# A one-core decoder step: opening rebuilt, key norm and state loads moved, two norms in quarters

### Which function is being tuned?

```python
xn = rmsnorm(h, norm1_w)
P = xn @ w_in                                  # 30 tiles of 128 columns and the two gates
prev_first = shift_prev @ w_in[:, :RW_COLS]    # the shift state is not normalised
yA, wkv = rwkv7_branch(rw_cur, rw_prev, wkv0)  # branch one: 8 heads of 64
#   kk = l2norm(k * rw_k_k)                    # the key norm
yB, conv, gdn = gdn_branch(qkv, z, a, b, ...)  # branch two: 4 heads of 128
#   o = rmsnorm(o, gdn_norm_w) * silu(z)       # the output norm
merged = sigmoid(gA) * (yA @ w_oA) + sigmoid(gB) * (yB @ w_oB)
h = (h + merged @ w_o)[:, n_meta:]
h = h + hier_moe(rmsnorm(h, norm2_w))          # 32 experts, 2 for each token
y = rmsnorm(h, norm_f_w)                       # the last norm
```

### Which lines change?

In the opening, `xT` comes in two halves, the eight columns of `norm1` ahead of the rest of `par`, and both weight tiles ahead of that rest. PE first runs 13 matmuls on ones whose result nobody reads. The sums of squares are made for four quarters of 80 columns in four strips of 32 rows, so the root and the reciprocal work on 80 columns; DVE lays the quarters out on a diagonal mask and one matmul with `sel_q` spreads them back over 128 rows. Tiles 0 and 1 run on `xw`, the input times `norm1` without the division by the root, and DVE's `evict_scaled` multiplies by `rs` while it takes them out of PSUM. `xnT` is written meanwhile, for tile 2 on.

In branch one, tile 8 and `wab` stand ahead of the spreading of the key norm. The states come in four pieces, one behind each of weight tiles 20 to 23.

In branch two, each chunk's outputs are squared as they leave PSUM, and multiplied by `gdn_norm` and `z` at once (`gate_outputs`). The sums are made in quarters of 72 columns, the reciprocal works on 72 columns, one DVE instruction lays them out by the new constant `quarter`, and four matmuls with `row_g` spread them. `yB` is released head by head. The first three tiles of branch two's output weights come through `oa_ring`; the other five stay in `ob_all`.

In the end, the last combine uses all eight banks, `acc` is squared and summed tile by tile, the norm is made in quarters of 72 columns and read from PSUM, and y is stored by four DMAs. What is computed stays the same.

```diff
+at_start = yA.rearrange("p t m -> p (t m)")
+ones_at_start, eps_at_start = at_start[:, 0:P], at_start[:, P:P + 1]
+sel_q, mask_q, rs_q, rs_diag = (at_start[:, lo:hi] for lo, hi in ((300, 428), (432, 752), (752, 752 + QN), (832, 1152)))
+xw = BK.rearrange("p t c x s -> p (t c x s)").rearrange("p (k n) -> p k n", k=KD)
...
-    sp.dma_start(xT[:, :, :], dram["xT"]).then_inc(S["ld_x"], 16)
-    sp.dma_start(par[:, :], dram["par"]).then_inc(S["ld_par"], 16)
+    sp.dma_start(xT[:, 0:4, :], dram["xT"][:, 0:4, :]).then_inc(S["ld_x"], 16)
+    sp.dma_start(par[:, 0:KD], dram["par"][:, 0:KD]).then_inc(S["ld_norm1"], 16)
+    sp.dma_start(xT[:, 4:, :], dram["xT"][:, 4:, :]).then_inc(S["ld_x1"], 16)
     for k in range(2):
         sp.dma_start(w_ring[k], dram["w_in"][k]).then_inc(S[f"ld_w{k}"], 16)
+    sp.dma_start(par[:, KD:], dram["par"][:, KD:]).then_inc(S["ld_par"], 16)
     sp.dma_start(cst[:, :], dram["cst"]).then_inc(S["ld_cst"], 16)
...
-            sp.dma_start(oa_ring[i % 3], dram["w_oab"][i][:, 0]).then_inc(S[f"ld_oa{i % 3}"], 16)
+            sp.dma_start(oa_ring[i % 3], dram["w_oab"][i % KD][:, i // KD]).then_inc(S[f"ld_oa{i % 3}"], 16)
...
-    for par_, rows_ in halves:
-        sp.dma_start(SW[rows_, :, :, par_ * C:par_ * C + C], dram["wkv_in"][rows_]).then_inc(S["ld_sw"], 16)
-    load_in(20, GB_T + 2)
+    for piece in range(4):
+        load_in(20 + piece, 21 + piece)
+        par_, b = piece % 2, piece // 2 * 4
+        rows_ = halves[par_][1]
+        sp.dma_start(SW[rows_, b:b + 4, :, par_ * C:par_ * C + C], dram["wkv_in"][rows_, b:b + 4]).then_inc(S["ld_sw"], 16)
+    load_in(24, GB_T + 2)
...
+    load_oa(3, KD + OB_RING)
...
-    sp.dma_start(ob_all.rearrange("p i k c -> p i (k c)"), dram["w_oab"][:, :, 1].rearrange("i p k c -> p i (k c)"))\
+    sp.dma_start(ob_all[:, OB_RING:].rearrange("p i k c -> p i (k c)"), dram["w_oab"][OB_RING:, :, 1].rearrange("i p k c -> p i (k c)"))\
...
-    sp.wait_ge(S["y_ready"], 1)
-    sp.dma_start(dram["y"], acc).then_inc(S["stores"], 16)
-    sp.wait_ge(S["stores"], 16 * 8)
+    for k in range(0, KD, 2):
+        sp.wait_ge(S["out_ready"], 2 + k // 2)
+        sp.dma_start(dram["y"][:, k:k + 2], acc[:, k:k + 2]).then_inc(S["stores"], 16)
...
+    for _ in range(13):
+        mm(bk(5, P), ones_at_start, ones_at_start, start=True, stop=True)
     for k in range(KD):
-        last = mm(bk(7, N), ones_at_start, t_sq[:, k, :], start=(k == 0), stop=(k == KD - 1))
+        if k % 4 == 0:
+            pe.wait_ge(S["rms_sq"], k // 4 + 1)
+        for q in range(4):
+            last = mm(bank[6][groups[q], 0:QN], ones_at_start[:, 0:B32], t_sq[:, k, quarters[q]],
+                      start=(k == 0), stop=(k == KD - 1))
...
+                    pe.wait_ge(S["xw"], k + 2 + k // 4)
...
-                last = mm(bk(n % 2, N), w_ring[n % 2][:, k, :], xnT[:, k, :], start=(k == 0), stop=(k == KD - 1))
+                last = mm(bk(n % 2, N), w_ring[n % 2][:, k, :], (xw if n < 2 else xnT)[:, k, :],
+                          start=(k == 0), stop=(k == KD - 1))
...
-    project(0, 4)
+    project(0, 1)
+    pe.wait_ge(S["rms_root"], 2)
+    mm(bk(7, N), sel_q, rs_diag, start=True, stop=True).then_inc(S["rms_mm"], 1)
+    project(1, 4)
...
-    project(7, 8)
+    project(7, 9)
...
-    project(8, 9)
...
     for h in range(HG):
-        last = mm(bank[3][groups[h], 0:M], sum_g[:, 0, :], sqg_o[:, h, :], start=True, stop=True)
+        for q in range(4):
+            last = mm(bank[3][groups[q], 0:QM], sum_g[h], sqg_o[:, h, QM * q:QM * q + QM], start=(h == 0), stop=(h == HG - 1))
...
     for h in range(HG):
-        mm(bk(4 + h, M), spread_g[groups[h], 0, :], srow[groups[h], 0:M], start=True, stop=True).then_inc(S["head_spread"], 1)
...
+        mm(bk(4 + h, M), row_g[:, h, :], o_diag, start=True, stop=True).then_inc(S["head_spread"], 1)
...
+        if i < OB_RING:
+            n = KD + i
+            pe.wait_ge(S[f"ld_oa{n % 3}"], 16 * (n // 3) + 16)
+            weights = oa_ring[n % 3]
+        else:
+            pe.wait_ge(S["ld_ob"], 16)
+            weights = ob_all[:, i]
         for k in range(T4):
-            last = mm(bk(2 + i % 2, M), ob_all[:, i, k, :], yB[:, k, :], start=(k == 0), stop=(k == T4 - 1))
+            if i == 0:
+                pe.wait_ge(S["yB"], k + 1)
+            last = mm(bk(2 + i % 2, M), weights[:, k, :], yB[:, k, :], start=(k == 0), stop=(k == T4 - 1))
         last.then_inc(S["ob_mm"], 1)
...
-        combine(E // 2, E // 2 + 1)
+        for j in range(KD):
+            mm(bk(j, M), ye[:, j * P:j * P + P], selT[:, 0:M], start=True, stop=True).then_inc(S["sp_comb"], 1)
...
     for k in range(KD):
-        last = mm(bk(7, M), K("ones"), xt2[:, k, 0:M], start=(k == 0), stop=(k == KD - 1))
+        pe.wait_ge(S["rms_sq"], 3 + KD + k)
+        for q in range(4):
+            last = mm(bank[0][groups[q], 0:QM], K("ones")[:, 0:B32], y_sq[:, k, QM * q:QM * q + QM], start=(k == 0), stop=(k == KD - 1))
...
+    pe.wait_ge(S["rms_root"], 5)
+    mm(bk(1, M), spread_g[:, 0, :], row_tmp[:, 0:M], start=True, stop=True).then_inc(S["rms_mm"], 1)
...
-    A(t_sq, xT[:, :, :], ACT.Square).then_inc(S["rms_sq"], 1)
+    act.sem_inc(S["psum_free"], 2)
+    for half, ld in enumerate(("ld_x", "ld_x1")):
+        act.wait_ge(S[ld], 16)
+        k = slice(4 * half, 4 * half + 4)
+        A(t_sq[:, k], xT[:, k, :], ACT.Square).then_inc(S["rms_sq"], 1)
+    nc.scalar.preload_act_table(ACT.Sqrt)
...
+    A(rs_q, bk(6, QN), ACT.Sqrt, bias=eps_at_start, scale=1.0 / D).then_inc(S["rms_root"], 1)
...
-    evict(0, 2)
...
+        lo = max(c * C, COL_S)
+        ins = A(sqg_o[:, :, lo - COL_S:c * C + C - COL_S], bk(7, HG, C)[:, :, lo - c * C:], ACT.Square)
+        if c == NC - 1:
+            ins.then_inc(S["head_sq"], 1)
...
-    act.wait_ge(S["o_sb"], NC)
-    A(sqg_o, oT[:, :, COL_S:], ACT.Square).then_inc(S["head_sq"], 1)
...
+    A(srow[:, 0:QM], bk(3, QM), ACT.Sqrt, bias=K("eps"), scale=1.0 / P).then_inc(S["head_root"], 1)
...
-    A(xt2[:, :, 0:M], acc, ACT.Square).then_inc(S["rms_sq"], 1)
...
+    nc.scalar.preload_act_table(ACT.Sqrt)
+    for j in range(KD):
+        act.wait_ge(S["moe_done"], j + 1)
+        A(y_sq[:, j, :], acc[:, j, :], ACT.Square).then_inc(S["rms_sq"], 1)
...
+    A(rs[:, 0:QM], bk(0, QM), ACT.Sqrt, bias=K("eps"), scale=1.0 / D).then_inc(S["rms_root"], 1)
...
+    dve.wait_ge(S["ld_norm1"], 16)
+    for half, ld in enumerate(("ld_x", "ld_x1")):
+        dve.wait_ge(S[ld], 16)
+        k = slice(4 * half, 4 * half + 4)
+        CP(xw[:, k, 0:NSEQ], xT[:, k, 0:NSEQ]).then_inc(S["xw"], 1)
+        for k in range(4 * half, 4 * half + 4):
+            TS(xw[:, k, NSEQ:], xT[:, k, NSEQ:], W("norm1")[:, k:k + 1], None, ALU.mult).then_inc(S["xw"], 1)
+    CP(xnT[:, :, 0:NSEQ], xT[:, :, 0:NSEQ])
+    dve.wait_ge(S["rms_root"], 1)
+    step(V.reciprocal(rs_q, rs_q))
+    step(V.memset(rs_q[0:B32, 0:NSEQ], 1.0))
+    TT(rs_diag.rearrange("p (q n) -> p q n", q=4), mask_q.rearrange("p (q n) -> p q n", q=4), over(rs_q, 4), ALU.mult)\
+        .then_inc(S["rms_root"], 1)
+
+    def evict_scaled(n):
+
+        dve.wait_ge(S["proj_done"], n + 1)
+        TT(proj[:, n, :], bk(n, N), rs[:, :], ALU.mult).then_inc(S["psum_free"], 1)
+
+    dve.wait_ge(S["rms_mm"], 2)
+    step(CP(rs[:, :], bk(7, N)))
+    evict_scaled(0)
+    for k in range(KD):
+        TT(xnT[:, k, NSEQ:], xw[:, k, NSEQ:], rs[:, NSEQ:], ALU.mult).then_inc(S["xn"], 1)
+    evict_scaled(1)
     dve.wait_ge(S["ld_par"], 16)
-    dve.wait_ge(S["rms_root"], 1)
...
-    step(V.reciprocal(rs[:, :], rs[:, :]))
-    CP(xnT[:, :, 0:NSEQ], xT[:, :, 0:NSEQ])
-    for k in range(KD):
-        STT(xnT[:, k, NSEQ:], xT[:, k, NSEQ:], W("norm1")[:, k:k + 1], rs[:, NSEQ:], ALU.mult, ALU.mult)\
-            .then_inc(S["xn"], 1)
...
+    def gate_outputs(c):
+
+        lo = max(c * C, COL_S)
+        dve.wait_ge(S["z_done"], 1)
+        dve.wait_ge(S["o_sb"], c + 1)
+        STT(yB[:, :, lo - COL_S:c * C + C - COL_S], oT[:, :, lo:c * C + C], W("gdn_norm"),
+            proj[:, RW_T + QKV_T:, lo:c * C + C], ALU.mult, ALU.mult).then_inc(S["o_gated"], 1)
...
+        if c:
+            gate_outputs(c - 1)
+    gate_outputs(NC - 1)
     dve.wait_ge(S["head_root"], 4)
-    V.reciprocal(srow[:, 0:M], srow[:, 0:M]).then_inc(S["head_inv"], 1)
-    dve.wait_ge(S["z_done"], 1)
+    step(V.reciprocal(srow[:, 0:QM], srow[:, 0:QM]))
+    TT(o_diag.rearrange("p (q n) -> p q n", q=4), spread(K("quarter"), QM), over(srow[:, 0:QM], 4), ALU.mult)\
+        .then_inc(S["head_inv"], 1)
     for h in range(HG):
         dve.wait_ge(S["head_spread"], 2 * T4 + 8 + h + 1)
-        o = oT[:, h, COL_S:]
-        step(STT(o, o, W("gdn_norm"), bk(4 + h, M), ALU.mult, ALU.mult))
-    TT(yB[:, :, :], oT[:, :, COL_S:], proj[:, RW_T + QKV_T:, COL_S:], ALU.mult).then_inc(S["yB"], 1)
+        if h == 0:
+            dve.wait_ge(S["o_gated"], NC)
+        TT(yB[:, h, :], yB[:, h, :], bk(4 + h, M), ALU.mult).then_inc(S["yB"], 1)
...
-        add(E // 2)
...
```

(12 more changed lines are left out.)

101 lines of the change are left out of this document (48 added, 53 removed).

### Where does the old version spend its time?

One profiled execution on the slowest core, in us unless ns is written; L12 is line 12 of the kernel. 1 busy time (PEld: TensorE's weight loads), 2 busy tenths in 40 slices (PEclk: granted clock), 3 DMA queues, 4 the chain that ended last, 5 costly groups with the idle time before them and its releaser, 6 DMA issues.

```text
span 1022.0 us, 13216 instructions
## 1 busy us (share of the span) xinstructions
PE 935.8 (92%) x5370; PEld 564.7 (55%) x5370; DVE 377.9 (37%) x818; ACT 180.3 (18%) x351; POOL 39.0 (4%) x89
## 2 busy tenths in 40 slices
PE   4979989989989699699689999999999999999994
PEld 2646757777567467477454555544455554445552
DVE  2265699646568435431510222211122220112223
ACT  2332001225431111101211111110111111011111
POOL 0000322400020000000000000000000000000000
PEclk8989999979889789799789999999999999999998
DMA  4322263202514131576129999999999999999931
GB/s 200 103 62 83 65 144 112 87 17 52 181 42 124 53 108 32 212 313 219 49 116 413 418 419 428 416 419 417 415 417 417 430 416 418 417 417 415 426 156 48
DMA packets 34965, 247.66 MB, mean 242 GB/s; under 512 B 11632, under 2 KB 12784, under 8 KB 22000
## 3 DMA queue, kind: packets, MB, share of 16 engines
q1 hardware_dynamic: 34928, 247.14, 61.6%
HBM read 242.21 MB, written 4.92 MB: 242 GB/s over the span
## 4 chain that ended last, share of the span: by engine, by line
PE 84%; DVE 8%; DMA 3%; ACT 3%; issue 1%; SPq 0%; DVEq 0%; ACTq 0%
PE bank L988 33%; PE bank L514 12%; PE bank L975 6%; PE bank L1023 6%; PE bank L523 3%; PE bank L898 3%; PE bank L888 2%; PE bank L818 2%; PE bank L979 1%; PE bank L660 1%; DVE sb_arena L1500 1%; DVE sb_arena L1497 1%; DMA sb_arena<-w_in 1%; PE bank L1006 1%; DMA sb_arena<-w_oab 1%
## 5 line engine op out<-in xcount | busy, mean ns | idle before, releaser
L988 PE MATMUL bank<-sb_arena 128*64 128x512 f32 x1536 | 333.9, 593 | 2.4 <-ACT sb_arena L1285 1.4
L988 PEld LDWEIGHTS bank<-sb_arena 128*64 128x64 f32 x1536 | 110.7, 136 | 213.5 <-issue 213.5
L514 PE MATMUL bank<-sb_arena 128*128 128x320 f32 x480 | 138.8, 450 | 10.1 <-DMA sb_arena<-w_in 5.1
L1880 DVE TENSOR_TENSOR sb_arena<-sb_arena,bank 128x512 f32<-128x512 f32 x16 | 11.0, 688 | 305.0 <-PE bank L988 305.0
L514 PEld LDWEIGHTS bank<-sb_arena 128*128 128x128 f32 x480 | 93.9, 198 | 53.1 <-issue 12.2
L1875 DVE TENSOR_TENSOR sb_arena<-sb_arena,bank 128x288 f32<-128x288 f32 x128 | 58.1, 455 | 82.4 <-PE bank L1023 78.4
L975 PEld LDWEIGHTS bank<-sb_arena 128*128 128x128 f32 x544 | 64.3, 197 | 17.3 <-issue 17.3
L975 PE MATMUL bank<-sb_arena 128*128 128x128 f32 x544 | 67.5, 283 | 4.2 <-DVE sb_arena L1860 4.2
L523 PE MATMUL bank<-sb_arena 128*128 128x288 f32 x256 | 68.3, 426 | 0.6 <-DMA sb_arena<-w_gab 0.6
L1023 PE MATMUL bank<-sb_arena 128*128 128x288 f32 x256 | 65.5, 408 | 1.2 <-ACT sb_arena L1298 1.2
L523 PEld LDWEIGHTS bank<-sb_arena 128*128 128x128 f32 x256 | 50.1, 200 | 19.7 <-issue 3.4
(11 more groups left out here) (353 smaller groups left out, 862.1 us busy)
## 6 DMA issues: line engine op xcount, KB each, us to landing
sb_arena<-w_gu SPq DMA_DIRECT2D x64, 2048.0 KB, 15.2
sb_arena<-w_dn SPq DMA_DIRECT2D x32, 2048.0 KB, 10.8
sb_arena<-w_in SPq DMA_DIRECT2D x30, 512.0 KB, 3.6
sb_arena<-w_gab SPq DMA_DIRECT2D x16, 512.0 KB, 3.7
sb_arena<-w_o SPq DMA_DIRECT2D x8, 512.0 KB, 3.6
sb_arena<-gdn_in SPq DMA_DIRECT2D x1, 2048.0 KB, 11.1
sb_arena<-w_oab SPq DMA_DIRECT2D x8, 256.0 KB, 2.7
gdn_s<-sb_arena SPq DMA_DIRECT2D x1, 2048.0 KB, 6.3
```

What stands on the lines that cost most here:

```text
L514: last = mm(bk(n % 2, N), w_ring[n % 2][:, k, :], xnT[:, k, :], start=(k == 0), stop=(k == KD - 1))
L988: last = mm(bank[b][half, :], rows[:, k, half], weights(s, k), start=(k == 0), stop=(k == n_k - 1))
```

### What were the times without the change?

| | |
|---|---|
| three runs | 1012.6, 1014.36 (median) and 1020.14 us |
| profiled execution: its own time | 1023.82 us |
| its span, first to last instruction | 1022.0 us |
| PE busy, share of the span | 92% |
| DVE, ACT busy | 37%, 18% |
| mean granted clock of PE | 0.95 |
| loop over the expert pairs | from about 513 to 1000 us of the span |

### What did the forecast say?

PE, 84% of the chain of waits, was taken as the bound, with its standstills and the half clock behind them. Savings of 13.8 + 9.0 + 6.9 + 6.6 + 7.3 = 43.6 us from 1014.36 gave 970.8 us, range 962 to 986.

### Did it help?

Run time went down by 4.1%.

The changed kernel took 975.07 us (median of 4 runs, 972.46 to 977.09), the kernel before, beside it, 1016.76 us (4 runs, 1012.6 to 1020.14). The ratio is 0.959, with a 95% interval of 0.9541 to 0.964. The forecast was 970.8 us, a ratio of 0.957 to the median it started from.

A forecast was written before the change was run, and what follows sets the result against it.

The forecast's parts named there:

- Opening: Start to end of tile 3: tile 0 starts at 8.9 us, root's chain hides under it; saves 13.8 us.
- Key norm: Branch one: PE's 6.32 us wait for the reciprocal and the half clock behind it go; saves 9.0 us.
- the rival of DVE as the bound: Branch one: DVE's 1.3 us slack goes, and half the key norm's gain with it; 975.3 us, chance 0.10.
- State loads: Projection tiles around tile 20: waits for weights and the slower tiles behind them go; saves 6.9 us.
- every piece is out before the next tile's load is issued: State loads: a piece at 2.3 us plus its weight tile at 1.25 uses 3.5 of a 4.31 us period.
- a tile from 20 on that waits for its weights: Projections: a sign that, if seen in the new profile, would show the prediction wrong.
- the rival of a fixed cost: State pieces and y stores: a DMA's time is fixed however small; 2.8 and 2.1 us lost, 975.7 us, chance 0.10.
- my estimate of 4 us of queue: State loads: at about 2.0 us fixed per DMA, two more pieces cost 4 us of queue.
- Branch two's norm: Branch two's tail: earlier sums, shorter reciprocal, output tiles from 429.05 us, ending at 445.5, not 452.1; saves 6.6 us.
- PE's MoE start and w_o loads move with the rest: After branch two's output tiles: the expert start and last projection's loads shift along, with no loss counted.
- End: Last addition to span's end: the norm saves 5.2 us and the smaller last store 2.1; together 7.3 us.
- the rival of the half clock at tiles 0 and 1: Half clock stays: tiles 0 and 1 lose 2.9 us, branch two's output tiles 2 more; 975.7 us, chance 0.15.

The follow-up runs named there:

- the one with the loads reordered: Changed kernel with fewer, wider unread products in PE's waits and last projection's loads ahead of half the first experts' load; 971.93 us, ratio 0.9541.
- the execution with eight pieces: Changed kernel with the states in eight DMAs of 128 KB behind tiles 20 to 27, not four of 256 KB; 975.18 us.
- Both kernels with fillings: Changed kernel with unread products put into PE's waits: narrow ones, 978.24 us; fewer and wider ones, with some loads also reordered, 971.93 us.

### Why was the prediction right, and where it was not?

*The sum.* 43.6 us was forecast; the medians moved by 41.7 and 43.7. Of the 4.3 us by which 970.8 missed, 2.4 lie in the base: I started from 1014.36, and beside the changed kernel the kernel before took 1016.76 (1016.07 to 1018.56 in the later sets). By stretches the five terms gave 42.3 us. They missed by -1.2, -0.3, -1.7, +1.3 and +0.6, and two stretches that the sum held at 0 gave -1.5 and +4.9. That the total came so near is in part luck.

*Opening, 13.8 forecast, 12.6 measured.* The mechanism is right, and the first profiles gave 13.3. The sums of four k's took 0.79 and 0.76 us (1.2 taken, 0.75 the best). What the first profile missed lies in tiles 1 to 3: 13.35 us from start to start, where 3 x 4.31 is 12.93; the weights of tile 2, issued at 13.38, landed only at 18.23 and held it up by 0.2. The rest lies between executions: in the second profile the input's second half landed at 7.75 us in place of 6.72 and tile 0 started at 9.78, and the kernel before was itself 0.7 us quicker to the end of tile 3.

*Key norm, 9.0 forecast, 8.7 measured.* Undoing it brought each piece back. The chunk products start without a wait for DVE, so the rival of DVE as the bound did not happen.

*State loads, 6.9 forecast, 5.2 measured.* The step that failed is "every piece is out before the next tile's load is issued", and the sign named for it, a tile from 20 on that waits for its weights, appeared: 0.8 to 1.0 us in all. I gave a piece 2.3 us, a quarter of the megabyte's 9.3, and its weight tile 1.25, the time of the bytes alone, though rows 6 have 3.6 us in the median from issue to landing of a weight tile. Issued together, the piece landed 5.1 us behind its issue (the median) and the weights up to 5.50 us behind theirs, against a period of 4.31. The waits came to a third of the 2.8 us that the rival of a fixed cost forecast; that a fixed cost makes them is not shown, since piece and weights share the time.

The Trainium skill, page "DMA: Bandwidth & Descriptors", section "Anatomy of one DMA", gives a fixed part of about 2.0 us for a DMA issued from GpSimd and puts most of it on the confirmation that the last byte has landed; that this time holds the queue, as my estimate of 4 us of queue took it, the section does not say. The DMAs here are issued by SP, and as an estimate they agree in kind: a store of 288 KB landed 2.1 us behind its issue and one of 1152 KB 4.2, which leaves 1.4 for no bytes at all. They do not bear out that more pieces must slow the kernel.

I also took the term as independent of the others: alone it gave 5.2 to 6.3, on top of the others 1.7.

*Branch two's norm, 6.6 forecast, 7.9 measured.* The start of the output tiles was right (8.4 us behind the last chunk output forecast, 8.2 and 7.5 measured). What was mis-sized is the half clock behind it: I let it last 1.4 us into the output tiles, and it was up when they began. Undone singly, the ring costs 7 us and the quarters 4 us up to the last output tile; together more than 7.9, because either undoing brings the half clock back.

*Not forecast: the last projection.* It waits 1.2 and 1.9 us for its third tile. SP issues 8 MB of expert weights from 393.5 us on, ahead of that tile's load at 416.0. I had written that "PE's MoE start and w_o loads move with the rest". The expert loads kept their distance behind the last chunk output (5.2 us before, 5.3 after), while the end of the output tiles came 7.5 us nearer to it, so the tile's load now meets them. The other runs with output tiles as early as these have the wait too, 1.5 to 3.1 us of it. The two in which these tiles end later behind the loads (all output weights in one load, the norm on 288 columns) and the one with the loads reordered do not.

*End, 7.3 forecast, 7.9 measured.* Both halves hold: 2.1 us at the store, as worked out, and a little more in the norm.

*The other rivals.* In both profiles of the changed kernel the clock was up where the sum counts on it, and it stayed at half at the spreading of branch two, where that was counted. But the rival of the half clock at tiles 0 and 1, priced at 2.9 us, came in the execution with eight pieces, where tile 3 ended 1.9 to 2.6 us later; the opening does not rule it out. The middle of the kernel, which the sum held at 0, differed by 2.9 and 3.7 us between two profiles of the same kernel: a sum made from one profile can't be surer than that.

### What carries over to other kernels?

A wait of the engine that sets the end is to be priced with the half clock behind it, and two edits that shorten the same standstill must not be credited with that twice. A transfer cut into pieces need not be cheap for each piece: it must only fit beside the work that covers it, and what has to fit is the time from issue to landing of the piece and of the load beside it, not that of the bytes. When a stage starts earlier, look at what the queue carries at the new time, since a load that was early before can be late now.

### What was not expected of the hardware?

- The clock column shows 1.00 from the span's start, but 13 products of 128 columns took 5.92 us there and 3.06 us at 311 us, where it shows 1.00 too. The trace's first record of the clock stands at 7.07 us in the first profile (13.70 us without the 13 products), so ahead of it the 1.00 is no measurement. In the opening, durations have to be read, not the column.
- The same state transfer ran at 160 GB/s in the kernel before and at 206 in the changed kernel with the old loads. The cause is open.
- Both kernels with fillings show a mean granted clock of 0.53 and 0.58 from 238 to 245 us and of 0.62 from 248 to 257 us, ahead of every added instruction (the changed kernel 1.00, and 0.92 and 1.00), and both stood 1.3 to 2.5 us for nothing shown in the last sums, which no other kernel here did. That added instructions shift how PE's program is loaded was argued for the second; it was not shown for either.
- No length of wait divides those behind which the clock fell from the others: behind 1.96 us (old loads) it stayed up; at the inverse with wide fillings it was still up behind 1.33 us and fell behind a further wait of 0.68 us.
